# The second mixer's first product on the un-normalised residual: a change of order in a two-layer transformer kernel

## The edit

The chunks of `fv` move to the head of the second layer's weights, and those of `dv` to where `fv` stood. ScalarE and VectorE split the residual, multiplied by the product of both norm weights (`gain2`), straight into `hhi` and `hlo`, quarter by quarter as it is finished; TensorE multiplies these by `fv0` and `fv1` token-major, before and after the roots are spread. The root of each token, which is a value per partition in that layout, is multiplied in when VectorE copies the result out (`fox_values`, formerly a plain copy). All three calls of `keep_clock` at this place go. `both_sums(0)` stands later within `down(10)` and `both_sums(1)` behind it. VectorE's split of the chunk after `fd9` comes before the residual additions. The normalised activations move to the other half of `hhi` and `hlo` (`home`), and later buffers there change halves too (not shown). `dv0` and `dv1` are multiplied, convolved and activated after the `fq` and `fk` units.

```diff
-W_IN2 = (("dq", DN, 2), ("dk", DN + 512, 2), ("dv", DN + 1024, 2), ("fq", FOX, 2), ("fk", FOX + 512, 2),
-         ("fv", FOX + 1024, 2), ("scc", SC + 512, 2), ("scv", SC + 1024, 2), ("scb", SC, 2), ("dz", DN_Z, 2),
+W_IN2 = (("fv", FOX + 1024, 2), ("dq", DN, 2), ("dk", DN + 512, 2), ("fq", FOX, 2), ("fk", FOX + 512, 2),
+         ("dv", DN + 1024, 2), ("scc", SC + 512, 2), ("scv", SC + 1024, 2), ("scb", SC, 2), ("dz", DN_Z, 2),
          ("gs", GATE + D, 4), ("gf", GATE, 4), ("gd", GATE + 2 * D, 4))
...
-    g_units += [(f"{n}{c}", "dve") for n in ("dq", "dk", "dv") for c in range(2)]
+    g_units += [(f"{n}{c}", "dve") for n in ("fv", "dq", "dk") for c in range(2)]
     g_units += [(f"{n}{c}", "act") for n in ("fq", "fk") for c in range(2)]
-    g_units += [(f"{n}{c}", o) for n, o in (("fv", "dve"), ("scc", "act"), ("scv", "dve"), ("scb", "act"),
+    g_units += [(f"{n}{c}", o) for n, o in (("dv", "dve"), ("scc", "act"), ("scv", "dve"), ("scb", "act"),
...
+        raw_hi, raw_lo = sem("raw_hi"), sem("raw_lo")
...
-            squares(lambda c: (x_new, c + 1))
-
             def adv(name):
 
                 if G[name] + RING < N_SPLIT:
                     split_hi(act, G[name] + RING)
+
+            adv("fd9")
+            act.wait_ge(weigh_ready, 2)
+            for g in range(4):
+                act.wait_ge(x_new, g + 1)
+                act.activation(SQ[:, 512 * g:512 * (g + 1)].rearrange("p (k t) -> p k t", k=2),
+                               XT[:, 2 * g:2 * g + 2, 0:T], ACT.Square).then_inc(sq_ready, 1)
+                for k in (2 * g, 2 * g + 1):
+                    ins = act.activation(hhi[:, T * k:T * (k + 1)], XT[:, k, 0:T], ACT.Copy, scale=gain2[:, k:k + 1])
+                ins.then_inc(raw_hi, 1)
...
             act.wait_ge(var_ready, 1)
             act.activation(tok_var, tok_var, ACT.Sqrt).then_inc(rstd_ready, 1)
-            adv("fd9")
-            norm_hi(HT2, 6)
+            adv("fd10")
+            norm_hi(HT2, 6, at=2048)
             m_wait("norm1")
             for n in range(2):
                 act.activation(x_std[:, P * n:P * (n + 1)], m_bank("norm1")[:, P * n:P * (n + 1)], ACT.Copy
                                ).then_inc(m_empty["act"], 1)
-            adv("fd10")
+            adv("fv0")
...
+            adv("fv1")
             m_wait("smg")
...
             conv_silu(*dn[2][:2])
-            conv_start(*dn[4])
             conv_silu(*dn[3][:2])
             head_squares(lk_sq, KC, 4)
...
-            conv_start(*dn[5])
-            conv_silu(*dn[4][:2])
-            head_std(("lk0", "lk1"), lk_std, 1.0)
-            conv_silu(*dn[5][:2])
             act.wait_ge(fgain_ready, 1)
             for n, sq in (("fq", fq_sq), ("fk", fk_sq)):
                 for c in range(2):
+                    if n == "fq" and c == 1:
+                        head_std(("lk0", "lk1"), lk_std, 1.0)
                     g_wait(f"{n}{c}")
...
-            adv("fv0")
+            conv_start(*dn[4])
...
-            adv("fv1")
+            conv_start(*dn[5])
             head_std(("sfk0", "sfk1"), fk_std, 1.0 / 64)
+            conv_silu(*dn[4][:2])
+            conv_silu(*dn[5][:2])
...
+            home = [0]
+
             def acts(w, k, lo=0, n=None):
                 n = n or w
-                return [h[:, w * k + lo:w * k + lo + n] for h in (hhi, hlo)]
+                at = home[0] + w * k + lo
+                return [h[:, at:at + n] for h in (hhi, hlo)]
...
-                    if last and t == 1 and nb in (4, 6):
-                        both_sums(nb // 2 - 2)
+                    if last and t == 1 and nb == 6:
+                        both_sums(0)
...
             down(FFT // 2 - 2)
             m_open("sum2")
             down(FFT // 2 - 1)
-            both_sums(2)
-            keep_clock(bank[4], 3)
-            both_sums(3).then_inc(m_full, 1)
-            keep_clock(bank[4], 5)
-            for n, u in enumerate(("sum3", "norm1")):
+            both_sums(1)
+
+            def values_raw(ks):
+
+                wh, wl = w_parts("fv0", KT)
+                bk = g_open("fv0") if ks[0] == 0 else g_bank("fv0")
+                for k in ks:
+                    if k % 2 == 0:
+                        pe.wait_ge(raw_hi, k // 2 + 1)
+                        pe.wait_ge(raw_lo, k // 2 + 1)
+                    for n in range(2):
+                        ins = product(bk[:, T * n:T * (n + 1)], acts(T, k, P * n, P), (wh[:, k, :], wl[:, k, :]),
+                                      k == 0 and n == 0, k == KT - 1, skip_group_check=True)
+                if ks[-1] == KT - 1:
+                    ins.then_inc(g_full, 1)
+
+            def spread_roots(n, u):
+
                 o = m_open(u)
                 pe.wait_ge(diag_ready, n + 1)
                 pe.matmul(o[:, 0:T], ones, diag[:, T * n:T * (n + 1)], start=True, stop=True).then_inc(m_full, 1)
-            keep_clock(bank[4], 5)
+            values_raw((0, 1))
+            both_sums(2)
+            values_raw((2, 3, 4))
+            both_sums(3).then_inc(m_full, 1)
+            values_raw((5, 6, 7))
+            spread_roots(0, "sum3")
+            spread_roots(1, "norm1")
+            gemm_tok("fv1", T)
+            home[0] = 2048
...
             gemm("dq1", T, part=(1,))
             gemm("dk0", T)
             gemm("dk1", T)
-            gemm("dv0", T)
...
-            gemm("dv1", T)
+            gemm("fq0", T)
             head_sums(("lk0", "lk1"), ones, lk_sq, 1)
-            for u in ("fq0", "fq1", "fk0", "fk1"):
+            for u in ("fq1", "fk0", "fk1", "dv0"):
                 gemm(u, T)
-            gemm_tok("fv0", T)
             pe.wait_ge(b2_loaded, 64)
...
-            gemm_tok("fv1", T)
+            gemm("dv1", T)
...
-            dve.tensor_tensor(gain2, par("norm_final", 8), par("g_mix", 8), ALU.mult)
+            link(dve.tensor_tensor(gain2, par("norm_final", 8), par("g_mix", 8), ALU.mult))
...
+            def adv(name):
+                if G[name] + RING < N_SPLIT:
+                    split_lo(dve, G[name] + RING)
+
+            def raw_low(g):
+
+                dve.wait_ge(raw_hi, g + 1)
+                for k in (2 * g, 2 * g + 1):
+                    s_ = slice(T * k, T * (k + 1))
+                    ins = dve.scalar_tensor_tensor(out=hlo[:, s_], in0=XT[:, k, 0:T], scalar=gain2[:, k:k + 1],
+                                                   in1=hhi[:, s_].bitcast(F32), op0=ALU.mult, op1=ALU.subtract)
+                ins.then_inc(raw_lo, 1)
+            adv("fd9")
             for c in range(4):
                 dve.wait_ge(*((down_bank, c + 1) if c < 3 else (down_used, FFT // 2)))
                 for h in range(2):
                     ins = residual(2 * c + h, bank[4 + c][:, T * h:T * (h + 1)], 40)
                 ins.then_inc(x_new, 1)
-
-            def adv(name):
-                if G[name] + RING < N_SPLIT:
...
+                if c > 0:
+                    raw_low(c - 1)
+            raw_low(3)
...
+            adv("fd10")
+
+            def fox_values(c):
+
+                dve.tensor_tensor(FV[:, :, T * c:T * (c + 1)], two(g_wait(f"fv{c}")),
+                                  both.unsqueeze(2).broadcast_to([P, 2, T]), ALU.mult).then_inc(g_empty["dve"], 1)
+            fox_values(0)
             dve.wait_ge(m_full, m_no("sum3") + 1)
             for g in range(4):
                 scaled(HT2, T, XT[:, :, 0:T], lambda k, n: gain2[:, k:k + 1], g, m_bank("sum3"))
                 if g > 0:
-                    low_parts(HT2, T, None, 12, g - 1)
-            low_parts(HT2, T, None, 12, 3)
-            adv("fd9")
-            adv("fd10")
+                    low_parts(HT2, T, None, 12, g - 1, 2048)
+            low_parts(HT2, T, None, 12, 3, 2048)
+
+            fox_values(1)
+            adv("fv0")
+            adv("fv1")
...
-            conv_dn(*dn[4])
...
-            conv_dn(*dn[5])
+            adv("fq0")
             dve.wait_ge(silu_done, 4)
             unit_norm(KC, lk_std, "lk1", 1.0, qk_ready)
-            for u in ("fq0", "fq1", "fk0", "fk1"):
+            for u in ("fq1", "fk0", "fk1"):
                 adv(u)
-
-            def fox_values(c):
-                u = f"fv{c}"
-                dve.tensor_copy(FV[:, :, T * c:T * (c + 1)], two(g_wait(u))).then_inc(g_empty["dve"], 1)
-                adv(u)
-            fox_values(0)
-            fox_values(1)
+            conv_dn(*dn[4])
+            conv_dn(*dn[5])
             dve.wait_ge(*g_done("fk1"))
```

More of the change, by code:

```diff
@@ L390, in build @@
         sm_sign, sm_coef = small[:, 214:215], small[:, 215:216]
-        yhi, ylo = ([h[:, 2048 + 1024 * (n % 2):3072 + 1024 * (n % 2)].rearrange("p (k t) -> p k t", t=T)
+        yhi, ylo = ([h[:, 1024 * (n % 2):1024 + 1024 * (n % 2)].rearrange("p (k t) -> p k t", t=T)
                      for n in range(3)] for h in (hhi, hlo))
-        phi, plo = (h[:, 3584:4096].rearrange("p (k t) -> p k t", t=T) for h in (hhi, hlo))
+        phi, plo = (h[:, 1536:2048].rearrange("p (k t) -> p k t", t=T) for h in (hhi, hlo))
```

(25 more changed lines are left out.)

## The computation

```python
x = x + g2 * conv_ffn(h2, w_up[l], conv_w[l], conv_b[l], w_down[l], rows)
...
return rmsnorm(x, norm_final)        # end of the first layer
...
h = rmsnorm_2(x, g_mix)              # the second layer begins
proj = h @ w_in
fox_qkv, fox_f, sc_bcv, dn_qkv, dn_b, dn_a, dn_z, br_gate = split_cols(proj, IN_SIZES)
fq, fk, fv = [t.reshape(bsz, seq, FOX_HEADS, FOX_HEAD_DIM) for t in jnp.split(fox_qkv, 3, axis=-1)]
y_fox = forgetting_attention(fq, fk, fv, fox_f, b_fox_f, fox_q_gain, fox_k_gain)
...
dn_qkv = jax.nn.silu(causal_dwconv(dn_qkv, dn_conv_w))
```

## The kernel as it stood

| | |
|---|---|
| median of 3 runs | 948.14 us (947.77 to 950.84) |
| span of the profiled execution, one of its own | 948.1 us |
| TensorE matmul busy | 919.9 us, 97% |
| TensorE weight load busy (overlaps the matmuls) | 865.4 us, 91% |
| VectorE busy | 738.4 us, 78% |
| ScalarE busy | 477.9 us, 50% |
| chain that ended last: TensorE, VectorE, ScalarE | 68%, 6%, 3% of the span |

### Its profile

The page is one execution under the profiler, slowest core; times in us unless marked ns, Lnnn a source line. Parts: engine busy times, 40 slices in busy tenths (PEclk is TensorE's granted clock), DMA queues, the critical chain, the costliest instruction groups (busy, mean ns, idle before and its releaser), DMA issues.

```text
span 948.1 us, 19814 instructions
## 1 busy us (share of the span) xinstructions
PE 919.9 (97%) x8598; PEld 865.4 (91%) x8598; DVE 738.4 (78%) x1101; ACT 477.9 (50%) x571; POOL 15.4 (2%) x35
## 2 busy tenths in 40 slices
PE   5999999899999999999999999999999999999997
PEld 3688999889989999999999999999999999999986
DVE  3689997988898989867967885555776997878863
ACT  3454544626545656448754853244546433444363
POOL 0000000002000000000200000000000000000000
PEclk8999999999999999999999999999999999999999
DMA  9997252655447758525553334433355555556531
GB/s 338 351 298 262 97 178 90 215 180 182 158 138 249 253 168 279 205 90 178 185 212 132 120 131 168 157 115 134 130 182 174 185 197 178 179 186 209 180 135 45
DMA packets 114022, 171.68 MB, mean 181 GB/s; under 512 B 3256, under 2 KB 96720, under 8 KB 109840
## 3 DMA queue, kind: packets, MB, share of 16 engines
q1 hardware_dynamic: 111680, 165.63, 51.9%
q0 software_dynamic: 1056, 2.36, 0.8%
q10 hardware_dynamic: 1200, 2.43, 0.7%
HBM read 169.34 MB, written 1.06 MB: 180 GB/s over the span
## 4 chain that ended last, share of the span: by engine, by line
PE 68%; DVE 6%; ACT 3%; issue 1%; DVEq 0%; ACTq 0%
PE bank L1191 21%; PE bank L1192 20%; PE bank L1193 20%; DVE wlo L638 3%; DVE arena L2356 1%; ACT whi L629 1%; PE bank L1785 1%; DVE arena L2445 1%; PE bank L1230 1%; PE bank L1703 1%; PE bank L1655 1%; PE bank L1776 1%; PE bank L1300 0%; PE bank L1673 0%; DVE raw L2098 0%
## 5 line engine op out<-in xcount | busy, mean ns | idle before, releaser
L1191 PE MATMUL bank<-hhi,whi 128*128 128x256 f32 (+1 forms) x1744 | 507.1, 291 | 9.1 <-DVE arena L2445 1.8
L1192 PE MATMUL bank<-hlo,whi 128*128 128x256 f32 (+1 forms) x1744 | 500.1, 287 | 0.0
L1193 PE MATMUL bank<-hhi,wlo 128*128 128x256 f32 (+1 forms) x1744 | 500.0, 287 | 0.0
L638 DVE TENSOR_TENSOR wlo<-raw,whi 128x2048 fp32r<-128x2048 f32 x131 | 299.6, 2289 | 102.5 <-ACT whi L629 83.7
L1191 PEld LDWEIGHTS bank<-hhi,whi 128*128 128x128 f32 x1744 | 334.0, 191 | 18.9 <-issue 14.0
L1192 PEld LDWEIGHTS bank<-hlo,whi 128*128 128x128 f32 x1744 | 334.1, 192 | 4.1 <-issue 1.2
L1193 PEld LDWEIGHTS bank<-hhi,wlo 128*128 128x128 f32 x1744 | 334.1, 192 | 2.5
L629 ACT ACTIVATE whi<-raw 128x2048 fp32r<-128x2048 f32 x131 | 250.3, 1913 | 133.6 <-PE bank L1193 124.4
L1191 PE MATMUL bank<-whi,hhi 128*128 128x256 f32 (+1 forms) x256 | 87.2, 341 | 0.8 <-ACT arena L1151 0.8
L1192 PE MATMUL bank<-wlo,hhi 128*128 128x256 f32 (+1 forms) x256 | 86.1, 336 | 0.0
L1193 PE MATMUL bank<-whi,hlo 128*128 128x256 f32 (+1 forms) x256 | 86.0, 336 | 0.0
(11 more groups left out here) (376 smaller groups left out, 793.7 us busy)
## 6 DMA issues: line engine op xcount, KB each, us to landing
raw<-in_w_up_dram SPq DMA_DIRECT2D x44, 1024.0 KB, 5.1
raw<-in_w_in_tiles_dram SPq DMA_DIRECT2D x32, 1024.0 KB, 4.8
raw<-in_w_down_dram SPq DMA_DIRECT2D x22, 1024.0 KB, 4.9
raw<-in_w_ada_dram SPq DMA_DIRECT2D x19, 1024.0 KB, 5.9
raw<-in_w_in_dram SPq DMA_DIRECT2D x14, 1024.0 KB, 5.8
raw<-in_w_branch_dram SPq DMA_DIRECT2D x6, 1024.0 KB, 5.1
arena<-in_w_ada_dram SPq DMA_DIRECT2D x10, 512.0 KB, 9.5
raw<-in_w_out_dram SPq DMA_DIRECT2D x4, 1024.0 KB, 5.2
```

What stands on the lines that cost most here:

```text
L638: dve.tensor_tensor(wlo[:, g % RING, :], raw[:, n % RING, :], whi[:, g % RING, :].bitcast(F32), ALU.subtract).then_inc(w_lo, 1)
L1191: pe.matmul(o, wh, ah, start=start, stop=False, **kw)
L1192: pe.matmul(o, wh, al, start=False, stop=False, **kw)
L1193: return pe.matmul(o, wl, ah, start=False, stop=stop, **kw)
```

## Forecast, written ahead of the run

TensorE was taken to bound the kernel: of 6.0 us of filler removed, about 2 us of idle time left 4.4 us gained net, the later stretch nothing, giving 943.9 us, range 941.5 to 947.5.

## Measured

About level: a run takes 0.34% more time than it did.

The changed kernel takes 952.74 us (median of 7 runs, 951.21 to 955.15) against 949.08 us (7 runs, 947.77 to 950.84) for the kernel before: ratio 1.0034, 95% interval 1.0019 to 1.0049. It is slower by a third of a per cent. The profiled execution spans 950.9 us against 948.1, 2.8 us more; single executions of one kernel lie 3 to 4 us apart, so the two differences agree within that.

The account below looks back on a forecast made before the run.

Parts of the forecast that it names:

- the hand-over: Between the first layer's last product and dq0: 11.5 us of fv products move in, dq0 starts 7 us later, 4.4 us gained net.
- the filler's 6.0: Three batches of matmuls on constants before dq0, 1.49 + 2.36 + 2.16 = 6.0 us, the gain if everything were hidden.
- about 2 us of idle time in pieces below 1 us: TensorE waiting before dq0, behind VectorE's earlier chunk split (2.29 us) and eight low parts (each estimated at 0.44 us).
- the later stretch: Where VectorE is full and TensorE lost 0.85 + 0.99 us: two convolutions leave, dq1's splits come later; put at nothing.
- The order of the splits: In the later stretch, the splits of dq1 come later than before; no separate size, set against the two convolutions leaving.

## Looking back

### Why the prediction was wrong

**The main cause.** The kernel became 3.7 us slower (949.08 to 952.74) because the change left TensorE without work for 6.64 us before the transposes of the decay rows; that stretch lost 7.2 us, more than the 4.4 us won at the hand-over. In the kernel before, the product of `dv0` stood between `dk1` and these transposes and ran while VectorE and ScalarE made the rows; the change moved `dv0` behind the attention keys. With TensorE's order alone altered, so that `fq0` runs before the transposes (and `fq1` moves up into its place), the changed kernel took 947.30 us, and the wait was gone; with the transposes moved ahead of `dv0` in the kernel before, nothing else touched, that kernel took 957.17 us instead of 949.27, and TensorE waited 5.53 us at the same place.

**The hand-over was forecast rightly.** The prediction traced the first normalised product, `dq0`, to 432.0 us with 11.5 us of value products done, and so a gain of 4.4 us out of the filler's 6.0; `dq0` started at 432.07. The small projection behind `dq0` started at 437.92 instead of 430.79, 7.1 us later, so 4.4 us were gained. The way there was a little different: about 2 us of idle time in pieces below 1 us were forecast, and the trace has one wait, 1.12 us. (The forecast of 943.9 us is 0.2 us more than 948.14 - 4.4; nothing hangs on it.)

**The clock fell, but not at the hand-over.** There it stayed at 1.00 (410 to 438 us), where value products now stood in the filler's place. It fell later: after the wait of 6.64 us it was 0.51 for 3.5 us. With TensorE kept busy up to the transposes, by 11.66 us of matmuls on constants, the same work behind them took 30.8 us and not 32.3, so this costs 1.5 us: the granted clock is 0.51 in the window after the idle stretch and 1.00 in the one after the busy stretch.

**The step that failed** is the sentence on the later stretch: that it loses two convolutions to a stretch with more room, "so I put it at nothing either way". It cost 7.2 us. The forecast looked at how full VectorE was and at TensorE's two waits for PSUM banks. The bank waits are minor: they go from 0.84 + 0.99 to 0.78 us, 1.0 us less. It did not ask what `dv0` was covering. The first product of `dv0` started at 450.59 and the transposes came at 456.42 in the kernel before, without a wait, because the scan that makes the rows ended at 455.13; with `dv0` behind the transposes instead, TensorE waited 5.53 us there in that kernel. The further 1.1 us of the 6.64 go with rows that come later in the changed kernel, as the next paragraph tells. The term that was missing is 6.6 (wait) + 1.5 (clock) - 1.0 (bank waits) = 7.1 us, against the 7.2 that the traces show.

**The order of the splits was named and not priced.** The prediction said that the splits of `dq1` come later and left it there. Both kernels split two weight chunks, `dq1` and `dk0`, on VectorE between the normalisation and the first convolution. In the kernel before, the two low halves run back to back, as ScalarE made the high half of `dq1` (L629) ahead of the normalisation, at 421.00. Its timelines, VectorE and then ScalarE:

```profile
428.20 4.49 DVE L638 TENSOR_TENSOR wlo<-raw,whi 128x2048 fp32r<-128x2048 f32 x2
433.22 2.43 DVE L2445 SCALAR_TENSOR_TENSOR arena<-bank,params,arena 128x255 f32<-128x255 f32 x6 [0.53 <-ACT arena L918]
...
454.40 0.73 DVE L2473 TENSOR_TENSOR_SCAN arena<-cf,arena 4x128 f32<-4x128 f32 x2
```

```profile
421.00 1.89 ACT L629 ACTIVATE whi<-raw 128x2048 fp32r<-128x2048 f32 x1
...
427.78 1.92 ACT L629 ACTIVATE whi<-raw 128x2048 fp32r<-128x2048 f32 x1
```

In the changed kernel `fv0` and `fv1` stand ahead of them in the list of chunks. ScalarE makes both high halves (L630) behind the normalisation, and VectorE sits idle 0.90 and 1.39 us until they are there (the trace names no releaser for the first, which ends where the high half does, at 436.64). The same timelines of the change, with the scan (L2526) that makes the rows:

```profile
436.74 2.29 DVE L639 TENSOR_TENSOR wlo<-raw,whi 128x2048 fp32r<-128x2048 f32 x1 [0.90 <-issue]
440.42 2.29 DVE L639 TENSOR_TENSOR wlo<-raw,whi 128x2048 fp32r<-128x2048 f32 x1 [1.39 <-ACT whi L630]
442.62 2.42 DVE L2498 SCALAR_TENSOR_TENSOR arena<-bank,params,arena 128x255 f32<-128x255 f32 x6
...
463.81 0.73 DVE L2526 TENSOR_TENSOR_SCAN arena<-cf,arena 4x128 f32<-4x128 f32 x2
```

```profile
434.73 1.91 ACT L630 ACTIVATE whi<-raw 128x2048 fp32r<-128x2048 f32 x1
...
438.41 1.91 ACT L630 ACTIVATE whi<-raw 128x2048 fp32r<-128x2048 f32 x1
```

From the small projection to the end of that scan it is 26.6 us (437.92 to 464.54) and was 24.3 us (430.79 to 455.13): 2.3 us more. All of it lies ahead of the first convolution, which starts 4.7 us behind the small projection and not 2.4; from there to the end of the scan both kernels take 21.9 us. That the order of the splits is the reason is read from the traces and was not tried by itself. It fits the loss that the mended order keeps: with `fq0` ahead of the transposes, the stretch from the small projection to the sums of the squares of the attention queries takes 54.1 us, 2.2 us more than the 63.4 - 11.5 = 51.9 us that would lose nothing, and the bank waits are 3.7 us where there were 1.8. So about half of the 4.4 us is left in the trace; the measured 947.30 us is 0.9986 of the kernel before, interval 0.9969 to 1.0003, which does not exclude that nothing is left.

### What to carry to other kernels

Before a unit of work is moved, ask what it covers where it stands: a product between two others may be the only thing that hides a chain on other engines, as `dv0` was here (without it in that place TensorE waited 5.53 us), and no wait shows that in the trace as long as it does. The sign to look for is a consumer that starts right behind the unit, without a wait, while its input was ready only shortly before: here 1.3 us (455.13 against 456.42). Work moved into one hole has to be checked against the hole that it leaves, and the cheapest check is to move only the consumer.

### What the runs showed of the hardware

TensorE did not take `fq0`, whose last weight half was split by 454.1 us and whose bank was free at 459.9, ahead of the transposes that waited until 464.69; moved ahead of them in the program, it ran from 459.10. In the kernel with `fq0` moved ahead, waits of 0.77, 1.95 and 0.99 us left the granted clock at 1.00 over 440 to 470 us; the waits of 5.53 us (transposes ahead of `dv0` in the kernel before) and 6.64 us (the change) were followed by 0.50 and 0.51.
